# First gate and up products on the un-normalised residual, and the rotary angles moved into the seventh feed-forward iteration

## The chip, the cores and the metric

The kernel runs on one core of a Trainium2 chip. The metric is the device time of one execution in microseconds. Before the change three runs took 1138.46, 1139.51 and 1139.93 us, a median of 1139.51 us. In the text PE is TensorE, ACT is ScalarE, DVE is VectorE, POOL is GpSimd and SP is SyncE, whose queue issues the weight loads.

## The reference, cut to what matters

A first block (a mixer of a linear-attention part and a recurrent part, then a gated feed-forward part) is followed by a second block (retention, stick-breaking attention, and a retrieval of 16 of 16384 experts in each of 8 heads for each token, at whose start and end rows of two big tables are gathered). There are 256 tokens of width 1024. The change touches the step from the first mixer's output to the feed-forward part of the first block:

```
h = h + mixed @ w_out                       # residual, (256, 1024)
hn = h * rsqrt(mean(h*h) + EPS) * ffn_norm_w # one factor for each token, one weight for each channel
gate, up = split(hn @ w_gate_up)            # 1024 -> 2 x 2816
h = h + (silu(gate) * up) @ w_down          # 2816 -> 1024
```

It also moves the reduction of the rotary angles (position times inverse frequency, brought into -pi to pi) that the second block's sine and cosine are made of:

```
ang = positions * inv_freq
cos = cos(ang); sin = sin(ang)
```

## The kernel before, in words

Activations stand transposed: a tile `hk(k)` has 128 channels on the partitions and 256 tokens along the free dimension, and k runs over 8 tiles. Weights come in units of 128 x 1024 words (512 KB), loaded by SP's queue into a ring of 16 slots (L409 and the lines before it); a load waits until the unit that stood in its slot has been used. Every matrix product of this part is made of three matmuls in a rounded format. A weight unit is split by ACT into a high part (`whi`, L1004) and by DVE into a rest that is written over the slot (`ring_lo`, L1484). The operand is split likewise, `xhi` by ACT (L1029) and `xlo` by DVE (L1504). A product is then high times high (L437), high times rest (L440), and rest times high (L454 or L465/L466).

Each engine has its own list of instructions, in an order written out by hand; they meet at semaphores only. How far ahead the weights are split is set by `Lookahead`: at most six units (`WS`) are split and unused at any time, and both ACT and DVE call `take` and `fill` at the same points of their lists. In the feed-forward loop iteration j splits, by these rules, the gate and up units of iteration j+2 at its end, and the down unit of j-1 at the start.

The order around the change. `residual` takes the four pairs of output-weight units `U_wo`; PE fills four banks of PSUM in turn. When a pair's products are done, DVE adds the bank to `hk(k)` (L1531), for two tiles k in each of four steps, ACT squares the tile (L1013), and DVE adds squares up (L1498). Between these steps ACT and DVE split the pairs of weights that the lookahead lets in: the last output pair after step 0, gate 0 and up 0 after step 1, gate 1 and up 1 around step 3. PE then runs `sums("n1", (4, 10))`: four matmuls on constants that keep it busy, the sum of squares over channels (L493, L496), and ten more on constants (L431). ACT makes the factor of each token as the exponential of minus half a logarithm (`root`, L1018, and `inv_root`, L1023), DVE multiplies every `hk(k)` by the weight and the factor into `xn` (L1511, in `normed`), ACT rounds it (L1029), and DVE makes the rest (L1504). The first pair of products, `gemm(..., fresh="n1")` for gate 0 and up 0, goes tile by tile with these.

After `normed` DVE computes the angles (L1724 to L1733) and then runs the loop over j = 0 to 21 of the feed-forward part: it splits weights, multiplies gate, its sigmoid (ACT, L1187) and up (L1770, L1772), makes the rest of the product (L1774), and, with what time is left, adds up the modulation vector of the second block on DVE itself (`ada_part`, L1744 and L1747): three units in each of iterations 0 to 4 and two in each later one, with a transposition and a reduction (L1752, L1757) in iteration 9. PE in iteration j multiplies gate j and up j and then, from j = 2, the down product of j-2. In each of its gate and up products it waits for the rest of the weight unit (`rest_of`) after the sixteen matmuls on the high part. Banks of PSUM go round by a counter: four of them in `residual`, three (`ring[0] = [0, 1, 2]`) in the feed-forward loop; `bank()` waits for the reader of whatever stood in the bank. ACT needs the angles only in iteration 12.

Of the kernel before, what the change touches and what calls it, by code (L numbers as in the profile page):

```python
# [129 lines left out]
def build(nc, xT, vecs, cst, decay, pos, w_in, w_out, w_gu, w_down, ada, w_in2, w_out2, w_q, w_iv, w_sv, w_rv, subk, lru_w,  # L130
          peer, out):
    ctx = ExitStack()
    with ctx:
# [5 lines left out]

        with nc.sbuf_tensor("ring_lo", [128, SLOTS * 1024], F32R) as ring_lo, \  # L140
                nc.sbuf_tensor("skip0", [128, 2 * 1024], F32), \
                nc.sbuf_tensor("skip1", [128, 12 * 1024], F32), \
                nc.sbuf_tensor("ahi", [128, 4 * T], F32R) as ahi, nc.sbuf_tensor("alo", [128, 4 * T], F32R) as alo:
            pass
        ring_sb = sb("ring_sb", SLOTS * 1024)
# [46 lines left out]
        xk = lambda k: one_(xn, k)  # L192
        hi_of = lambda k: one_(xhi, k)
        lo_of = lambda k: one_(xlo, k)
        ah_of = lambda j: one_(ahi, j % 4)
        al_of = lambda j: one_(alo, j % 4)
        kc = lambda k: slice(k * 128, (k + 1) * 128)
# [112 lines left out]
        def rest_of(u):  # L310
            return LOV.at(u)
# [23 lines left out]
        posi = arena[:, 13 * 1024:13 * 1024 + T].bitcast(I32)  # L335
        accm, acct, x1s = arena[:, 2 * 1024:8 * 1024], blk(9, 3 * 1024), blk(6, 2048)
        sgm = [arena[:, i * T:(i + 1) * T] for i in range(4)]
        sub = [subk_sb[:, 0:1024], subk_sb[:, 1024:2048]]
        r1, r2 = one_(rstd, 0), one_(rstd, 1)
        rq2, rk2, sbq, sbk, rv, sv, rgs = (blk(i) for i in range(7))  # L340
# [71 lines left out]
        def pe(e):  # L412
# [29 lines left out]
            def gemm(us, name, until, mid=None, fresh=None):  # L442
                b = bank(until)
                where[name] = b
                if fresh is not None:
                    for u in us:
                        e.wait_ge(*HI.at(u))
                    for k in range(KD):
                        for i, u in enumerate(us):
                            o = one_(pb[b], i)  # L450
                            product(o, u, kc(k), k, hi_of, lo_of, k == 0 and i == 0, True, (fresh, k) if i == 0 else False)
                            if k == 0:
                                e.wait_ge(*rest_of(u))
                            mm = e.matmul(o, lo_w(u)[:, kc(k)], hi_of(k), start=False, stop=k == KD - 1, skip_group_check=True)  # L454
                            if k == KD - 1:
                                mm.then_inc(*USED.up(u))
                    return
                for i, u in enumerate(us):
                    o = one_(pb[b], i)
                    e.wait_ge(*HI.at(u))  # L460
                    for k in range(KD):
                        product(o, u, kc(k), k, hi_of, lo_of, k == 0, False)
                    e.wait_ge(*rest_of(u))
                    for k in range(KD - 1):
                        e.matmul(o, lo_w(u)[:, kc(k)], hi_of(k), start=False, stop=False)  # L465
                    e.matmul(o, lo_w(u)[:, kc(KD - 1)], hi_of(KD - 1), start=False, stop=True).then_inc(*USED.up(u))  # L466
                    if i == 0 and mid is not None:
                        mid()

            def gemm_tok(us4, name, until, mid=None):  # L470
                bs = [bank((until[0], (until[1], tile))) for tile in range(2)]
# [152 lines left out]
                    e.matmul(pb[b][:, :], c_("ones"), half(sq, hp), start=True, stop=True).then_inc(*PH.up(("hn", hp)))  # L624

            residual(U_wo, "wo", VN, hg_norm)
            sums("n1", (4, 10), (AN, ("n1", "ln")))

            def fold_sums(half_):

# [9 lines left out]
            for i in range(4):  # L640
                bank((VN, ("dn", 2 * i + 1)), 4 + i)
            for j in range(NF):
                gemm([U_gate[j], U_up[j]], ("gu", j), (VG, ("glu", j)), fresh="n1" if j == 0 else None)
                if j < 2:
                    continue
                k = j - 2
                u = U_dn[k]
                e.wait_ge(*HI.at(u))
                e.wait_ge(*rest_of(u))
                e.wait_ge(*GHI.at(k))  # L650
                e.wait_ge(*GLO.at(k))
                for n in range(8):
                    o = one_(pb[4 + n // 2], n % 2)
                    product(o, u, kc(n), k, ah_of, al_of, k == 0 and n % 2 == 0, True)
                    mm = e.matmul(o, lo_w(u)[:, kc(n)], ah_of(k), start=False, stop=False, skip_group_check=True)  # L655
                mm.then_inc(*USED.up(u))
# [339 lines left out]
        def act(e):  # L996
# [41 lines left out]
            def residual(us8, name, between):  # L1038
# [5 lines left out]
                for i in range(4):  # L1044
# [3 lines left out]
                    for j in range(2):  # L1048
                        e.wait_ge(*VN.at((name, 2 * i + j)))
                        square({"wo": "n1", "wo2": "n3"}[name], 2 * i + j)  # L1050
                    split(new[1:])
                    if i < 2:
                        split(la.fill())
# [116 lines left out]
                        e.activation(hi_of(k), one_(eb, k), ACT.Copy).then_inc(*XHI.up(("wo", k)))  # L1170

            residual(U_wo, "wo", hg_norm)
            root("n1")
            inv_root("n1")
            x_hi("n1")
# [3 lines left out]
            for j in range(NF + 2):  # L1179
                if j < NF:  # L1180
                    take([U_gate[j], U_up[j]])
                    s = sgm[j % 4]
                    e.wait_ge(*USED.at(U_up[j]))
                    if j >= 4:
                        e.wait_ge(*GLO.at(j - 4))
                        e.wait_ge(*GHI.at(j - 4))
                    e.activation(s, one_(pb[where["gu", j]], 0), ACT.Sigmoid).then_inc(*AG.up(("sg", j)))  # L1187
                    e.wait_ge(*VG.at(("glu", j)))
                    if j >= 4:
                        e.wait_ge(*USED.at(U_dn[j - 4]))  # L1190
# [287 lines left out]
        def dve(e):  # L1478
# [21 lines left out]
            def normed(name, scale, rs, shift=None):  # L1500
# [12 lines left out]
                        low(k - 1)  # L1513
                low(KD - 1)

            def residual(us8, name, between, gate=None):
                us = [us8[2 * i:2 * i + 2] for i in range(4)]
                nm = {"wo": "n1", "wo2": "n3"}[name]
# [4 lines left out]
                for i in range(4):  # L1523
# [3 lines left out]
                    for j in range(2):  # L1527
# [5 lines left out]
                            e.scalar_tensor_tensor(out=hk(k), in0=o, scalar=gate(k), in1=hk(k), op0=MUL, op1=ADD).then_inc(*VN.up((name, k)))  # L1533
                        if k:
                            part(nm, k - 1)
                    split(la.fill() if i < 2 else new)


# [174 lines left out]

            residual(U_wo, "wo", hg_norm)
            normed("n1", lambda k: vc("ffn", k), one_(rstd, 0))


            ang, kk_, rr_ = cosT[:, :], one_(stdt, 0), one_(stdt, 1)
# [2 lines left out]
            c2 = float(np.float32(round((2 * math.pi - c1) * 2 ** 21) / 2 ** 21))  # L1721
            c3 = 2 * math.pi - c1 - c2
            PI_ = 3.1415925
            e.tensor_scalar(ang, ang, c_("invf"), None, MUL).then_inc(*VR.up("ang0"))  # L1724
            e.wait_ge(*VR.at("ang0"))
            e.tensor_scalar(kk_, ang, 1.0 / (2 * math.pi), MAGIC, MUL, ADD).then_inc(*VR.up("ang1"))
            e.wait_ge(*VR.at("ang1"))
            e.tensor_scalar(kk_, kk_, -MAGIC, None, ADD).then_inc(*VR.up("ang2"))
            e.wait_ge(*VR.at("ang2"))
            for i, cc in enumerate((c1, c2, c3)):  # L1730
                e.scalar_tensor_tensor(out=ang, in0=kk_, scalar=-cc, in1=ang, op0=MUL, op1=ADD).then_inc(*VR.up(("ang3", i)))
                e.wait_ge(*VR.at(("ang3", i)))
            e.tensor_scalar(ang, ang, PI_, -PI_, MIN, MAX).then_inc(*VR.up("ang"))  # L1733

            def ada_part(n):
                k, c = ada_kc(n)
# [26 lines left out]
            for j in range(NF + 2):  # L1765
                if j < NF:
                    take([U_gate[j], U_up[j]])
                    s, b = sgm[j % 4], where["gu", j]
                    e.wait_ge(*AG.at(("sg", j)))
                    e.tensor_tensor(s, one_(pb[b], 0), s, MUL).then_inc(*VG.up(("silu", j)))  # L1770
                    e.wait_ge(*VG.at(("silu", j)))
                    e.tensor_tensor(s, s, one_(pb[b], 1), MUL).then_inc(*VG.up(("glu", j)))  # L1772
                    e.wait_ge(*GHI.at(j))
                    e.tensor_tensor(al_of(j), s, ah_of(j).bitcast(F32), SUB).then_inc(*GLO.up(j))  # L1774
                for n_ in ada_at[j]:
# [4 lines left out]
                        sums_of_32(0)  # L1780
                if 2 <= j < NF:
                    take([U_dn[j - 2]], 1)
                if j == 14:
                    e.wait_ge(*AR.at("sinh"))
                    e.tensor_tensor(rr_, rr_, rr_, MUL).then_inc(*VR.up("rr"))
# [591 lines left out]
```

## Time and profile before

| | us |
|---|---|
| median of three runs | 1139.51 |
| lowest and highest | 1138.46, 1139.93 |
| the profiled execution's own time | 1137.43 |
| its span in the trace | 1135.5 |
| PE busy | 1018.7 (90%) |
| DVE busy | 850.7 (75%) |
| ACT busy | 419.9 (37%) |
| POOL busy | 289.9 (26%) |

All times of the trace are counted from the start of the span. The first block runs to about 330 us, the first product of the second begins at 334.9 us, POOL's first gathers fall at about 460 us, and from about 480 us to the end the gather of expert rows keeps the DMA engines at 0.9 or more of their time. A row of a timeline gives the start of an instruction, its duration, its engine and line, what it writes and reads, how many like it follow each other without a gap (xN, the duration then covering all), and in brackets how long the engine stood idle before it and what released it. Matmuls overlap in the pipeline: one of 256 columns is listed with 0.28 us, and the next starts 0.12 us later.

### The profile page before, as it was taken

How to read it: one execution, taken by the hardware profiler on the slowest of the kernel's cores; microseconds unless marked ns; L12 is line 12 of the kernel's file. 1: busy time of each engine (PE TensorE's matmuls, PEld its weight loads, DVE VectorE, ACT ScalarE, POOL GpSimd, SP SyncE). 2: the span in 40 equal slices, each digit the busy share in tenths (PEclk: the TensorE clock that was granted, in tenths of full speed). 3: DMA queues.
4: the chain of work that ended last, by engine and by line, in shares of the span. 5: the costliest groups of instructions: out<-in, count | busy, mean ns of one | idle time of the engine just before them, and what ended most of it. 6: DMA issues, size and time to landing. Idle time of an engine off the chain costs nothing.

```text
span 1135.5 us, 14403 instructions
## 1 busy us (share of the span) xinstructions
PE 1018.7 (90%) x5146; PEld 711.0 (63%) x5146; DVE 850.7 (75%) x1789; ACT 419.9 (37%) x839; POOL 289.9 (26%) x262
## 2 busy tenths in 40 slices
PE   7999999999999999999999998787867887767896
PEld 7999999999998877966655554233323333223342
DVE  6988699999867984686797776776776677677555
ACT  5646544445356654352322231221221122122121
POOL 0000000000000000144555544444444444445440
PEclk9999999999999999999999999989999999998999
DMA  9633479889828334599999999999999999999995
GB/s 358 223 136 106 149 256 360 329 302 334 308 77 326 138 112 154 224 381 421 422 420 420 422 420 421 422 421 421 421 422 422 421 422 421 422 421 422 420 422 215
DMA packets 68183, 378.61 MB, mean 333 GB/s; under 512 B 7568, under 2 KB 7952, under 8 KB 35600
## 3 DMA queue, kind: packets, MB, share of 16 engines
q0 software_dynamic: 37152, 268.45, 57.0%
q1 hardware_dynamic: 29808, 106.09, 25.4%
q10 hardware_dynamic: 1152, 3.15, 0.8%
q8 instruction: 42, 0.69, 0.3%
q14 instruction: 29, 0.24, 0.1%
HBM read 376.61 MB, written 1.05 MB: 333 GB/s over the span
## 4 chain that ended last, share of the span: by engine, by line
PE 51%; DMA 32%; DVE 11%; ACT 3%; issue 2%; SPq 0%; POOL 0%; DVEq 0%; ACTq 0%; POOLq 0%
DMA ring_sb<-in_peer,idsb 32%; PE pb L437 8%; PE pb L440 8%; PE pb L940 7%; PE pb L943 7%; PE pb L465 5%; DVE ring_lo L1484 2%; PE pb L894 2%; DVE ring_sb L2179 2%; PE pb L655 2%; PE pb L880 2%; PE pb L819 1%; PE pb L466 1%; PE pb L484 1%; PE pb L482 1%
## 5 line engine op out<-in xcount | busy, mean ns | idle before, releaser
L2179 DVE CUSTOM_DVE_ANT_0 ring_sb<-ring_sb,arena 128x1024 f32<-128x1024 f32 x138 | 168.8, 1224 | 73.5 <-DMA ring_sb<-in_peer,idsb 72.2
L940 PE MATMUL pb<-ring_sb,arena 128*128 128x512 f32 x276 | 153.5, 639 | 74.0 <-ACT arena L1418 74.0
L2280 POOL DMA_INDIRECT ring_sb<-in_peer,idsb x136 | 155.8, 1146 | 213.0 <-PE pb L943 190.2
L437 PE MATMUL pb<-xhi,whi 128*128 128x256 f32 x704 | 178.8, 289 | 2.9 <-DVE arena L1913 2.0
L2280 POOL DMA_INDIRECT arena<-in_peer,idsb x38 | 41.6, 1094 | 539.6 <-DVE idsb L2070 475.0
L440 PE MATMUL pb<-xlo,whi 128*128 128x256 f32 x704 | 175.8, 285 | 0.2
L1413 ACT ACTIVATE arena<-arena 128x4 f32<-128x4 f32 (+2 forms) x77 | 15.7, 205 | 432.2 <-DVE arena L2179 432.1
L1484 DVE TENSOR_TENSOR ring_lo<-ring_sb,whi 128x1024 fp32r<-128x1024 f32 x126 | 147.5, 1217 | 11.2 <-ACT whi L1004 11.1
L943 PE MATMUL pb<-ring_sb,arena 128*128 128x512 f32 x276 | 148.8, 622 | 0.0
L940 PEld LDWEIGHTS pb<-ring_sb,arena 128*128 128x128 f32 x276 | 52.0, 200 | 146.6 <-issue 145.5
L437 PEld LDWEIGHTS pb<-xhi,whi 128*128 128x128 f32 x704 | 134.7, 191 | 6.9 <-issue 3.2
L440 PEld LDWEIGHTS pb<-xlo,whi 128*128 128x128 f32 x704 | 134.8, 191 | 2.6 <-issue 1.4
L1004 ACT ACTIVATE whi<-ring_sb 128x1024 fp32r<-128x1024 f32 x126 | 125.3, 1047 | 9.8 <-DMA ring_sb<-in_w_down 8.7
L943 PEld LDWEIGHTS pb<-ring_sb,arena 128*128 128x128 f32 x276 | 55.7, 202 | 72.0 <-issue 72.0
L1418 ACT ACTIVATE arena<-cs,arena 128x128 f32<-128x128 f32 x256 | 83.2, 391 | 19.4 <-DVE arena L2185 19.1
L2179 DVE CUSTOM_DVE_ANT_0 whi_rows<-whi_rows,arena 128x1024 f32<-128x1024 f32 x39 | 47.7, 1224 | 46.9 <-DMA whi_rows<-in_peer,idsb 46.9
L465 PE MATMUL pb<-xhi,ring_lo 128*128 128x256 f32 x546 | 78.3, 283 | 0.1
L465 PEld LDWEIGHTS pb<-xhi,ring_lo 128*128 128x128 f32 x546 | 71.1, 192 | 0.3 <-DVE ring_lo L1484 0.3
L2179 DVE CUSTOM_DVE_ANT_0 arena<-arena 128x1024 f32<-128x1024 f32 x38 | 46.5, 1223 | 23.9 <-DMA arena<-in_peer,idsb 23.5
L940 PE MATMUL pb<-arena 128*128 128x512 f32 x76 | 41.5, 629 | 22.1 <-ACT arena L1418 22.1
L440 PE MATMUL pb<-alo,whi 128*128 128x256 f32 x208 | 58.2, 285 | 0.8 <-DVE alo L1699 0.8
L437 PE MATMUL pb<-ahi,whi 128*128 128x256 f32 x208 | 58.5, 286 | 0.0
(393 smaller groups left out, 1781.8 us busy)
## 6 DMA issues: line engine op xcount, KB each, us to landing
ring_sb<-in_ada SPq DMA_DIRECT2D x48, 512.0 KB, 5.5
ring_sb<-in_w_gu SPq DMA_DIRECT2D x44, 512.0 KB, 6.8
ring_sb<-in_w_in SPq DMA_DIRECT2D x38, 512.0 KB, 7.7
ring_sb<-in_w_down SPq DMA_DIRECT2D x22, 512.0 KB, 5.9
ring_sb<-in_w_out SPq DMA_DIRECT2D x16, 512.0 KB, 3.5
ring_sb<-in_w_q SPq DMA_DIRECT2D x8, 512.0 KB, 4.0
whi_rows<-in_w_q SPq DMA_DIRECT2D x6, 512.0 KB, 9.3
ring_sb<-in_peer,idsb POOLq DMA_INDIRECT x136, 27.2
```

What stands on the lines that cost most here:

```text
L437: e.matmul(o, hi_w(u)[:, c], xh(k), start=start, stop=False, skip_group_check=skip)
L440: e.matmul(o, hi_w(u)[:, c], xl(k), start=False, stop=False, skip_group_check=skip)
L465: e.matmul(o, lo_w(u)[:, kc(k)], hi_of(k), start=False, stop=False)
L655: mm = e.matmul(o, lo_w(u)[:, kc(n)], ah_of(k), start=False, stop=False, skip_group_check=True)
L880: mm = e.matmul(pb[b][:, j * 128:(j + 1) * 128], slot(u)[:, kc(k)], xk(k)[:, tile * 128:(tile + 1) * 128], start=k == 0 and j == 0, stop=k ...
L940: mm = e.matmul(pb[4 + 2 * tile][:, :], dgr[col % 8], o[:, 1024:1536], start=begin, stop=end)
L943: e.matmul(pb[5 + 2 * tile][:, :], dgr[col % 8], o[:, 1536:2048], start=begin, stop=end).then_inc(*PU.up(("row", col)))
L1004: e.activation(hi_w(u), slot(u), ACT.Copy).then_inc(*HI.up(u))
L1418: e.activation(dgr[col % 8], c_("ident"), ACT.Copy, scale=ae[:, col:col + 1]).then_inc(*AD.up(("dg", col)))
L1484: e.tensor_tensor(lo_w(u), slot(u), hi_w(u).bitcast(F32), SUB).then_inc(*LOV.up(u))
L2179: e.tensor_tensor_reduce(o, o, h2t[tile], 1.0, 0.0, MUL, ADD, aa[:, col:col + 1]).then_inc(*VD.up(("dot", col)))
L2280: e.indirect_dma_start(rows_at[s], None, peer, bass.IndirectOffsetOnAxis(ap=idsb[:, col:col + 1], axis=0)).then_inc(s_row[s], 16)
```

## The change: what it does

- The residual tile times the norm's weight, without the tokens' factors, is rounded by ACT into a new tile `hh_of(k)` right after its square, and DVE makes its rest in `hl_of(k)` (`first_rest`). Both tiles stand in parts of `arena` that are free at that time.
- PE multiplies gate 0 and up 0 with these (`gemm_ahead`): first the sixteen matmuls of gate 0 on the high part, tile by tile; then the sum of squares, whose constant matmuls are dropped (`(0, 0)` for `(4, 10)`); then the rest of gate 0, and up 0.
- DVE multiplies the bank of both by the tokens' factors into `gu0`, and sigmoid and products of iteration 0 read that. `normed` and the split of `xn` stay, for iteration 1 and later ones; iteration 1 is now the one that goes tile by tile (`fresh`).
- ACT splits gate 2 and up 2 before the root, DVE after `normed`, around the multiplication into `gu0`; both did it in iteration 0.
- The angles are computed at the end of DVE's iteration 6.

```diff
+            def gemm_ahead(us, name, until, of, between):
+                b = bank(until)
+                where[name] = b
+                for i, u in enumerate(us):
+                    o = one_(pb[b], i)
+                    e.wait_ge(*HI.at(u))
+                    for k in range(KD):
+                        product(o, u, kc(k), k, hh_of, hl_of, k == 0, True, (of, k) if i == 0 else False)
+                    e.wait_ge(*rest_of(u))
+                    if i == 0:
+                        between()
+                    for k in range(KD):
+                        mm = e.matmul(o, lo_w(u)[:, kc(k)], hh_of(k), start=False, stop=k == KD - 1, skip_group_check=True)
+                    mm.then_inc(*USED.up(u))
...
             residual(U_wo, "wo", VN, hg_norm)
-            sums("n1", (4, 10), (AN, ("n1", "ln")))
...
-                gemm([U_gate[j], U_up[j]], ("gu", j), (VG, ("glu", j)), fresh="n1" if j == 0 else None)
+                if j == 0:
+                    gemm_ahead([U_gate[0], U_up[0]], ("gu", 0), (VG, "gu0"), "h1",
+                               lambda: sums("n1", (0, 0), (AN, ("n1", "ln"))))
+                else:
+                    gemm([U_gate[j], U_up[j]], ("gu", j), (VG, ("glu", j)), fresh="n1" if j == 1 else None)
...
                         square({"wo": "n1", "wo2": "n3"}[name], 2 * i + j)
+                        if name == "wo":
+                            k = 2 * i + j
+                            e.activation(hh_of(k), hk(k), ACT.Copy, scale=vc("ffn", k)).then_inc(*XHI.up(("h1", k)))
...
             residual(U_wo, "wo", hg_norm)
+            split(la.fill())
             root("n1")
...
-                    e.wait_ge(*USED.at(U_up[j]))
+                    if j:
+                        e.wait_ge(*USED.at(U_up[j]))
+                    else:
+                        e.wait_ge(*VG.at("gu0"))
...
+            def first_rest(k):
+                e.wait_ge(*XHI.at(("h1", k)))
+                e.scalar_tensor_tensor(out=hl_of(k), in0=hk(k), scalar=vc("ffn", k), in1=hh_of(k).bitcast(F32), op0=MUL,
+                                       op1=SUB).then_inc(*XLO.up(("h1", k)))
...
                         if k:
                             part(nm, k - 1)
+                            if name == "wo":
+                                first_rest(k - 1)
+                    if name == "wo" and i == 3:
+                        first_rest(7)
                     split(la.fill() if i < 2 else new)
...
             normed("n1", lambda k: vc("ffn", k), one_(rstd, 0))
+            ahead = la.fill()
+            split(ahead[0:1])
+            e.wait_ge(*USED.at(U_up[0]))
+            rs = one_(rstd, 0).unsqueeze(1).broadcast_to([128, 2, T])
+            e.tensor_tensor(v3(gu0, T), v3(pb[where["gu", 0]][:, :], T), rs, MUL).then_inc(*VG.up("gu0"))
+            split(ahead[1:2])
...
+                if j == 6:
+                    angles()
```

## Rows read from the trace of the kernel before

**Rows 1.** The page: busy time of PE, and the chain that ended last.

```profile
PE 1018.7 (90%) x5146; PEld 711.0 (63%) x5146; DVE 850.7 (75%) x1789; ACT 419.9 (37%) x839; POOL 289.9 (26%) x262
PE 51%; DMA 32%; DVE 11%; ACT 3%; issue 2%; SPq 0%; POOL 0%; DVEq 0%; ACTq 0%; POOLq 0%
```

**Rows 2.** Stretches of the loop: length, busy PE, PEld, DVE, ACT, POOL, clock, DMA.

```profile
200.00:220.00 20.00, 20.00 (x169) 20.00 (x168) 18.70 (x22) 8.34 (x13) 0.00 (x0) 1.00 0.93 337
...
280.00:300.00 20.00, 20.00 (x169) 20.00 (x168) 16.89 (x20) 10.01 (x13) 0.00 (x0) 1.00 0.91 327
```

**Rows 3.** Timeline of PE from the sum of squares to iteration 1's end.

```profile
135.40 0.67 PE L493 MATMUL pb<-sq,cs 128*128 128x256 f32 x2
...
136.77 2.39 PE L431 MATMUL pb<-cs 128*128 128x128 f32 x20
139.23 0.36 PE L437 MATMUL pb<-xhi,whi 128*128 128x256 f32 x1
...
145.40 0.28 PE L437 MATMUL pb<-xhi,whi 128*128 128x256 f32 x1
...
151.04 0.28 PE L466 MATMUL pb<-xhi,ring_lo 128*128 128x256 f32 x1
```

**Rows 4.** Timeline of ACT: weight splits, root, and a later rounding with a pointer operand.

```profile
124.08 1.99 ACT L1004 ACTIVATE whi<-ring_sb 128x1024 fp32r<-128x1024 f32 x2
...
136.97 0.47 ACT L1018 ACTIVATE stdt<-pb,cs 128x256 f32<-128x256 f32 x1
137.47 0.42 ACT L1023 ACTIVATE rstd<-stdt 128x256 f32<-128x256 f32 x1
...
334.23 0.91 ACT L1031 ACTIVATE xhi<-xn,small 128x256 fp32r<-128x256 f32 x2 [0.71 <-DVE xn L1511]
```

**Rows 5.** Timeline of DVE in the four steps of the residual.

```profile
122.97 0.75 DVE L1531 TENSOR_TENSOR hT<-hT,pb 128x256 f32<-128x256 f32 x2 [2.39 <-PE pb L533]
125.22 2.36 DVE L1484 TENSOR_TENSOR ring_lo<-ring_sb,whi 128x1024 fp32r<-128x1024 f32 x2 [1.50 <-ACT whi L1004]
...
134.49 0.42 DVE L1531 TENSOR_TENSOR hT<-hT,pb 128x256 f32<-128x256 f32 x1 [0.79 <-PE pb L533]
```

**Rows 6.** Timeline of DVE: a bank read, the norm, the angles, a later rest.

```profile
105.36 0.68 DVE L1701 TENSOR_TENSOR arena<-pb,arena 128x512 f32<-128x512 f32 x1
...
138.16 0.88 DVE L1511 SCALAR_TENSOR_TENSOR xn<-hT,vv,rstd 128x256 f32<-128x256 f32 x2
...
144.42 0.35 DVE L1724 TENSOR_SCALAR cosT<-cosT,cs 128x256 f32<-128x256 f32 x1
...
147.05 2.35 DVE L1484 TENSOR_TENSOR ring_lo<-ring_sb,whi 128x1024 fp32r<-128x1024 f32 x2
...
335.57 0.48 DVE L1506 SCALAR_TENSOR_TENSOR xlo<-xn,small,xhi 128x256 fp32r<-128x256 f32 x1
```

**Rows 7.** Timelines: DVE's rests of iterations 3 and 11, PE's first use.

```profile
159.43 3.49 DVE L1484 TENSOR_TENSOR ring_lo<-ring_sb,whi 128x1024 fp32r<-128x1024 f32 x3
...
161.72 1.00 PE L465 MATMUL pb<-xhi,ring_lo 128*128 128x256 f32 x7
...
229.25 3.49 DVE L1484 TENSOR_TENSOR ring_lo<-ring_sb,whi 128x1024 fp32r<-128x1024 f32 x3
...
230.84 1.00 PE L465 MATMUL pb<-xhi,ring_lo 128*128 128x256 f32 x7
```

**Rows 8.** Timeline of PE in the gather: matmuls after long stops.

```profile
706.32 1.10 PE L940 MATMUL pb<-ring_sb,arena 128*128 128x512 f32 x2 [3.64 <-ACT arena L1418]
...
806.86 2.04 PE L940 MATMUL pb<-ring_sb,arena 128*128 128x512 f32 x2 [3.03 <-ACT arena L1418]
808.70 1.77 PE L943 MATMUL pb<-ring_sb,arena 128*128 128x512 f32 x2
...
1070.14 2.05 PE L940 MATMUL pb<-ring_sb,arena 128*128 128x512 f32 x2 [2.82 <-ACT arena L1418]
```

**Rows 9.** The stretch of the stop at 806.86: length, busy PE, clock, DMA.

```profile
805.00:810.00 5.00, 3.14 (x4) 0.68 1.02 423
```

More of the change, by code:

```diff
@@ L141, in build @@
                 nc.sbuf_tensor("skip0", [128, 2 * 1024], F32), \
-                nc.sbuf_tensor("skip1", [128, 12 * 1024], F32), \
+                nc.sbuf_tensor("skip1", [128, 6 * 1024], F32), \
+                nc.sbuf_tensor("hhi", [128, 2048], F32R) as hhi, nc.sbuf_tensor("hlo", [128, 2048], F32R) as hlo, \
+                nc.sbuf_tensor("skip2", [128, 2 * 1024], F32), \
                 nc.sbuf_tensor("ahi", [128, 4 * T], F32R) as ahi, nc.sbuf_tensor("alo", [128, 4 * T], F32R) as alo:
@@ L194, in build @@
         lo_of = lambda k: one_(xlo, k)
+        hh_of = lambda k: one_(hhi, k)
+        hl_of = lambda k: one_(hlo, k)
         ah_of = lambda j: one_(ahi, j % 4)
@@ L337, in build @@
         sgm = [arena[:, i * T:(i + 1) * T] for i in range(4)]
+        gu0 = arena[:, 2 * T:4 * T]
         sub = [subk_sb[:, 0:1024], subk_sb[:, 1024:2048]]
@@ L1186, in act @@
                         e.wait_ge(*GHI.at(j - 4))
-                    e.activation(s, one_(pb[where["gu", j]], 0), ACT.Sigmoid).then_inc(*AG.up(("sg", j)))
+                    e.activation(s, one_(pb[where["gu", j]], 0) if j else one_(gu0, 0), ACT.Sigmoid).then_inc(*AG.up(("sg", j)))
                     e.wait_ge(*VG.at(("glu", j)))
@@ L1723, in dve, with angles @@
             PI_ = 3.1415925
[L1724 to L1733, printed above, removed]
+            def angles():
+                e.tensor_scalar(ang, ang, c_("invf"), None, MUL).then_inc(*VR.up("ang0"))
+                e.wait_ge(*VR.at("ang0"))
+                e.tensor_scalar(kk_, ang, 1.0 / (2 * math.pi), MAGIC, MUL, ADD).then_inc(*VR.up("ang1"))
+                e.wait_ge(*VR.at("ang1"))
+                e.tensor_scalar(kk_, kk_, -MAGIC, None, ADD).then_inc(*VR.up("ang2"))
+                e.wait_ge(*VR.at("ang2"))
+                for i, cc in enumerate((c1, c2, c3)):
+                    e.scalar_tensor_tensor(out=ang, in0=kk_, scalar=-cc, in1=ang, op0=MUL, op1=ADD).then_inc(*VR.up(("ang3", i)))
+                    e.wait_ge(*VR.at(("ang3", i)))
+                e.tensor_scalar(ang, ang, PI_, -PI_, MIN, MAX).then_inc(*VR.up("ang"))
             def ada_part(n):
@@ L1768, in dve @@
                     s, b = sgm[j % 4], where["gu", j]
+                    gate, up = (one_(pb[b], i) if j else one_(gu0, i) for i in range(2))
                     e.wait_ge(*AG.at(("sg", j)))
-                    e.tensor_tensor(s, one_(pb[b], 0), s, MUL).then_inc(*VG.up(("silu", j)))
+                    e.tensor_tensor(s, gate, s, MUL).then_inc(*VG.up(("silu", j)))
                     e.wait_ge(*VG.at(("silu", j)))
-                    e.tensor_tensor(s, s, one_(pb[b], 1), MUL).then_inc(*VG.up(("glu", j)))
+                    e.tensor_tensor(s, s, up, MUL).then_inc(*VG.up(("glu", j)))
                     e.wait_ge(*GHI.at(j))
```

## The prediction

> **What bounds the kernel now.** I read the page first: PE is busy 90% of the span, and the chain that ended last is 51% PE, then 32% DMA [rows 1]. The DMA share of the chain is the gather of the last stage, which can begin only when the chain before it is done, so a microsecond lost or won before it should come through one to one. Next the table by stretches: in the feed-forward loop PE runs without a gap, one matmul each 0.12 us (169 in 20 us), but at 200 us DVE is busy 18.7 of the same 20 us, at 280 us 16.9 [rows 2]. The reader should keep both in mind: whatever moves PE in the loop moves the end, and DVE has little room.
>
> How little is seen by laying DVE's timeline against PE's. PE waits for the rest of a gate unit after sixteen matmuls. The rests of gate 3, up 3 and down 1 start at 159.43 and take 3.49 us, so gate 3 is ready at 159.43 + 1.22 = 160.65, and PE first uses it at 161.72: 1.03 us to spare with 0.04 for the semaphore. In iteration 9 DVE also has its transposition and reduction, and the block with gate 11 starts at 229.25, is ready at 230.47, and PE uses it at 230.84: 0.33 us to spare [rows 7]. From the angles' end to there DVE's timeline has no stop except some 0.5 us in each iteration in which ACT rounds for it (18.7 busy and two to three of these fill the 20 us). So any lateness of DVE before 229 us above a third of a microsecond becomes a stop of PE at gate 11. That is the bound that this change meets.
>
> **PE's part.** Before: the last output matmul is done at 134.45, 0.04 ahead of the add that it releases at 134.49 [rows 5]; sum of squares 135.40 to 136.77, 1.37 us for six matmuls; constants until 139.16; iteration 0 from 139.23 to 145.40, 6.17 us, paced by the split of xn where 48 matmuls at 0.12 are 5.76; iteration 1 done issuing at 151.16 (151.04 + 0.12) [rows 3]. The most that could be won: all but the sum of squares goes between 134.45 and 139.23, 4.78 - 1.37 = 3.4 us, and 0.4 of pacing.
>
> What is late instead is the split of the residual. I walk through it with these steps: an add or part sum on DVE, the next one 0.33 us later (two adds in 0.75, one is 0.42) [rows 5]; a scalar-tensor-tensor 0.48 long, the next 0.40 later (two in 0.88) [rows 6]; a weight split on ACT 1.04 long, 0.95 apart (two in 1.99); ACT's rounding with a pointer operand 0.51 long and 0.40 apart (two in 0.91) [rows 4], a plain square 0.42 and 0.33; a rest of weights 1.22 long, 1.14 apart (two in 2.36 [rows 5], three in 3.49 [rows 7]); 0.03 to 0.05 us for a semaphore. The trace has no copy with a pointer scale. From below it is a plain one (0.33 apart), from above one that has to wait for its whole predecessor (0.51); I take 0.40, the row with a pointer. Four such copies lie on the path, so the bounds are -0.3 and +0.4 us.
>
> - Step 0: adds at 122.97 and 123.30 as now. ACT now does square, copy, square, copy and reaches the last output pair at 124.89 instead of 124.08. DVE's rests start at 126.03 instead of 125.22, and the add of step 1 behind them at 126.03 + 2.28 = 128.31.
> - Step 1: add, part, rest 1, add, part, rest 2: 128.31, 128.64, 128.97, 129.37, 129.70, 130.03. ACT: square 3 at 129.82, copy 3 at 130.15, gate 0 at 130.55; DVE's rests of gate 0 and up 0 from 131.62, step 2 from 133.90.
> - Step 2: 133.90, 134.23, 134.56, 134.96, 135.29, 135.62. ACT's copy 5 starts at 135.74, then gate 1 (136.14), so square 6 is at 137.09.
> - Step 3: add 6 at 136.02 (now 134.49, where PE set it), rest 5 at 136.68, add 7 at 137.08. Copy 6 ends 137.93, rest 6 137.97 to 138.45; copy 7 ends 138.66, rest 7 138.70 to 139.18.
>
> PE's new first product takes its bank by the counter; by my count of `bank()` calls this is bank 2, which step 3 of the residual used last, so PE waits for add 7 too: it stands from 134.45 to 137.54. That costs nothing further, since rest 7 is not there before 139.18. Gate 0 on the high part is through at 139.46, the sum of squares at 140.98, the rest of gate 0 at 141.79, up 0 at 144.67. Iteration 1 goes tile by tile behind xn, which comes in time (below), and ends at 150.43 instead of 151.16. So PE is only 0.7 us ahead, not 3.8.
>
> **DVE's part, which decides.** After step 3 DVE makes the rests of gate 1 and up 1 until 141.38. ACT splits up 1 (138.55), and then by the new fill gate 2 and up 2 (139.50, 140.45), so its root starts at 141.48, 0.5 us behind the sum of squares, and with 0.92 us to the factor's end (136.97 to 137.89) [rows 4] the norm on DVE starts at 142.43 instead of 138.16 [rows 6]: 4.27 us late. These are 3.2 us of eight new rests and about 1.1 of waits for ACT. The norm has the same length, 6.26 us, to 148.69. The angles are gone here: 147.05 - 144.42 = 2.63 us. The product into `gu0` is new, 128 x 512 from a bank, 0.68 long and 0.60 apart by the gate product of that shape [rows 6] (between 0.33, a half-size one, and 0.75). So iteration 0's products are 4.27 - 2.63 + 0.60 = 2.24 us later than now.
>
> Iteration 3: gate 3's rest is ready at 160.65 + 2.24 = 162.89, while PE, 0.73 earlier, would want it at 161.0: it stops about 1.9 us (some of it perhaps already at down 0) and goes on at 162.93, 1.2 us behind today's 161.72. In iteration 6 the angles come back on DVE, 2.63 us: lateness 4.87 from there. Nothing on DVE absorbs it, as it has no idle time until gate 11, which becomes ready at 230.47 + 4.87. PE is then 4.87 - 0.33 = 4.5 us behind today, with a second stop of 3.2 us (bounds: 4.0 and 5.1 with the copy's bounds and those of `gu0`). After it DVE gains on PE (an iteration is 8.64 on PE, (230.84 - 161.72) / 8 [rows 7], and DVE's busy share falls to 16.9 of 20 [rows 2]), so no more is lost, and nothing is given back: PE is without a gap there already.
>
> The dropped constants (fourteen matmuls) and the later loads cost nothing: SP's loads behind `ada` units shift with DVE, and so does who needs them. In total +4.5 us: the profiled execution 1137.43 + 4.5 = 1141.9, and, as that execution lay 2.1 below the median of the runs, the median 1139.51 + 4.5 = 1144.0.
>
> **A rule of the skill against this change.** In the gather PE stands 2.2 to 4.0 us 27 times, and after 11 of these its pairs of matmuls take up to 2.04 instead of 1.10 us, as at 806.86 after 3.03 us, but not at 706.32 after 3.64 [rows 8]; in the 5 us around 806.86 the granted clock is 0.68, so for a part of them 1.2 and not 2.4 GHz [rows 9]. The dropped constants were what filled PE before the norm. The Trainium skill (TensorE: Matmul & The Clock Gate, "What's actually happening") says that the slow clock is the default and activity releases it. By that rule a stop here can cost more than its length, which is the first rival.
>
> **Rivals.** (1) The clock falls in a stop. There are two new ones of about 3.1 and 3.2 us. The price, from rows 8: the two pairs start 808.70 - 806.86 = 1.84 us apart and the second lasts 1.77 instead of 1.02, together 1.7 us. In the first stop it delays the sum of squares by up to 1.7, of which 0.5 is covered by ACT: +1.2. In the second it goes to the end in full: +1.7. So 1145.2 to 1146.9. For it: 11 of 27; against it: PE is denser here than in the gather.
> (2) DVE's lateness is partly hidden: it decides only at gate 3 (+1.2), and not at gate 11. For it: DVE has two `ada` units and not three in an iteration from 5 on, and gains on PE; against it: 0.33 us to spare at gate 11. 1140.8.
> (3) The other side: the residual's split finds cover, because PE's waits are the ones that set the end before 150 us, and DVE catches up. If DVE's rests run in its present idle time in the residual (2.39, 1.50, 0.79 us [rows 5]), the norm is hardly late, the angles' leaving gives DVE 2.6 us, and PE keeps 0.7 to 3.4 us: 1138.8 to 1136.1. It decides if the norm starts before about 139 us. Against it: idle time in front of a wait on ACT is lengthened by ACT's copies, not filled.
>
> **Chances.** My case 0.50, (1) 0.22, (2) 0.14, (3) 0.14, of which 0.09 is the full gain. A measurement of this kernel can tell 0.2%, 2.3 us. Slower by more: 0.50 + 0.22 = 0.72. Faster by more: 0.09. Within: 0.14 + 0.05 = 0.19. The range is 1140.6 to 1146.9: from case (2) to case (1), leaving out (3).
>
> **What would show it.** Right: PE idle about 3 us before the first new product, released by DVE's add; the norm's first instruction on DVE at about 142.4; stops of PE of 1.9 us in all up to iteration 3 and about 3 us in iteration 11, both released by the rests; the angles at about 207 us. Wrong: the norm at 139 to 140, or no stop at gate 11.

## The result, and the profile after

The changed kernel took 1146.03 us (median of six runs, 1145.14 to 1147.94), the kernel before, run beside it, 1138.99 us: 7.0 us slower by the two medians. The ratio is 1.0066 with a 95% interval of 1.0055 to 1.0077; here and in the table below it is taken over all executions and not from the two medians, so it can differ a little from their quotient. One of the ten executions of run e10 below, at 1432.07 us with a mean granted clock of 0.655 where its others had 0.97 to 0.98, is left out of its comparison. The forecast was 1144.0 us, 4.5 slower, in a range of 1140.6 to 1146.9. The direction and the place where DVE makes PE stop were those forecast; one term of the sum, the clock, was put at zero and is worth about 2.5 us.

The page of the changed kernel, to be held against rows 1:

```profile
span 1143.4 us, 14366 instructions
PE 1025.3 (90%) x5118; PEld 712.8 (62%) x5118; DVE 854.7 (75%) x1798; ACT 423.0 (37%) x847; POOL 289.0 (25%) x262
PE 42%; DMA 32%; DVE 17%; ACT 5%; issue 4%; POOL 0%; SPq 0%; DVEq 0%; ACTq 0%; POOLq 0%
```

Fourteen matmuls on constants are gone (28 fewer instructions on PE), and PE is busy for longer all the same, 1025.3 for 1018.7 us. The chain that ended last has 17% of DVE in it where it had 11, and 42% of PE where it had 51: over part of the span it has gone over to DVE.

PE's timeline in the changed kernel, with its stops:

```profile
137.67 0.36 PE L442 MATMUL pb<-hhi,whi 128*128 128x256 f32 x1 [3.32 <-DVE hT L1566]
...
139.44 0.41 PE L445 MATMUL pb<-hlo,whi 128*128 128x256 f32 x1
139.65 0.41 PE L442 MATMUL pb<-hhi,whi 128*128 128x256 f32 x1
...
164.23 1.10 PE L470 MATMUL pb<-xhi,ring_lo 128*128 128x256 f32 x7 [1.34 <-DVE ring_lo L1514]
...
237.03 1.47 PE L470 MATMUL pb<-xhi,ring_lo 128*128 128x256 f32 x7 [2.92 <-DVE ring_lo L1514]
238.29 0.41 PE L471 MATMUL pb<-xhi,ring_lo 128*128 128x256 f32 x1
```

The three stops are where the prediction had them: before the first new product, released by DVE's add (L1566, which frees the bank), at gate 3 and at gate 11, both released by the rests of the weights (L1514). Their lengths are 3.32, 1.34 and 2.92 us, where the prediction had 3.1, 1.9 and 3.2. The first use of gate 11's rest is at 237.03 for 230.84 [rows 7], 6.19 us later. The rows also show what the forecast left out. At 139.44 two matmuls start 0.21 us apart and last 0.41, where before they had 0.12 and 0.28.

The stretches around the two long stops (length, busy PE, granted clock, DMA share, GB/s):

```profile
134.00:137.00 3.00, 0.35 (x3) 1.00 0.80 236
137.00:140.00 3.00, 2.33 (x14) 0.76 0.26 107
140.00:143.00 3.00, 3.00 (x14) 0.67 0.03 5
...
236.00:240.00 4.00, 2.97 (x15) 0.69 0.73 250
240.00:244.00 4.00, 4.00 (x31) 0.88 0.97 358
```

In both the granted clock falls below 1 just after PE has stood still, so for part of the stretch it is 1.2 and not 2.4 GHz. At gate 3, after 1.34 us, it stays at 1.00.

DVE's timeline in the changed kernel, at the points of rows 6 and 7:

```profile
143.69 0.88 DVE L1541 SCALAR_TENSOR_TENSOR xn<-hT,vv,rstd 128x256 f32<-128x256 f32 x2 [2.50 <-ACT rstd L1046]
...
152.84 0.42 DVE L1816 TENSOR_TENSOR arena<-arena 128x256 f32<-128x256 f32 x1
...
206.65 0.35 DVE L1771 TENSOR_SCALAR cosT<-cosT,cs 128x256 f32<-128x256 f32 x1
...
235.76 3.49 DVE L1514 TENSOR_TENSOR ring_lo<-ring_sb,whi 128x1024 fp32r<-128x1024 f32 x3
```

The norm starts at 143.69 for 138.16 [rows 6], and the block with gate 11's rest at 235.76 for 229.25 [rows 7], 6.51 us late. Less the third of a microsecond that was spare there, this is PE's 6.19.

For the experiments one row sums up all that comes before the gather: POOL's first gather. It starts at 475.48 us in the kernel before (not at about 460, as said further up) and at 482.93 in the changed one (+7.45). Here are the kernel before and then the changed one; each such time is from one profiled execution.

```profile
475.48 1.07 POOL L2280 DMA_INDIRECT arena<-in_peer,idsb  x1 [475.03 <-DVE idsb L2070]
...
482.93 1.08 POOL L2328 DMA_INDIRECT arena<-in_peer,idsb  x1 [482.49 <-DVE idsb L2118]
```

### The profile page after: what moved, and what is told of

It reads as the page before. It is cut to its first block, busy times and chain, and to the rows that moved or that the text cites. A ratio compares the mean times of both kernels' runs of the same rounds, so it can differ in the third digit from the quotient of the medians.

```text
span 1143.4 us, 14366 instructions
## 1 busy us (share of the span) xinstructions
PE 1025.3 (90%) x5118; PEld 712.8 (62%) x5118; DVE 854.7 (75%) x1798; ACT 423.0 (37%) x847; POOL 289.0 (25%) x262
## 4 chain that ended last, share of the span: by engine, by line
PE 42%; DMA 32%; DVE 17%; ACT 5%; issue 4%; POOL 0%; SPq 0%; DVEq 0%; ACTq 0%; POOLq 0%
DMA whi_rows<-in_peer,idsb 25%; PE pb L963 9%; PE pb L966 8%; DVE ring_lo L1514 6%; DMA ring_sb<-in_peer,idsb 5%; PE pb L442 5%; PE pb L445 5%; PE pb L470 3%; PE pb L917 2%; DVE arena L1792 2%; PE pb L903 1%; PE pb L842 1%; PE pb L678 1%; DMA ring_sb<-in_w_down 1%; PE pb L504 1%
## 5 line engine op out<-in xcount | busy, mean ns | idle before, releaser
L963 PE MATMUL pb<-ring_sb,arena 128*128 128x512 f32 x276 | 158.1, 657 | 71.4 <-ACT arena L1448 71.3
L2328 POOL DMA_INDIRECT ring_sb<-in_peer,idsb x136 | 151.1, 1111 | 214.8 <-PE pb L966 192.6
L442 PE MATMUL pb<-xhi,whi 128*128 128x256 f32 x688 | 175.8, 290 | 2.9 <-DVE arena L1961 1.4
L445 PE MATMUL pb<-xlo,whi 128*128 128x256 f32 x688 | 172.5, 285 | 0.2
L1514 DVE TENSOR_TENSOR ring_lo<-ring_sb,whi 128x1024 fp32r<-128x1024 f32 x126 | 147.8, 1220 | 10.7 <-ACT whi L1027 10.7
L966 PE MATMUL pb<-ring_sb,arena 128*128 128x512 f32 x276 | 152.1, 635 | 0.0
L963 PEld LDWEIGHTS pb<-ring_sb,arena 128*128 128x128 f32 x276 | 53.3, 205 | 145.9 <-issue 144.8
L445 PEld LDWEIGHTS pb<-xlo,whi 128*128 128x128 f32 x688 | 132.5, 193 | 2.4 <-issue 1.4
L966 PEld LDWEIGHTS pb<-ring_sb,arena 128*128 128x128 f32 x276 | 57.1, 207 | 74.8 <-issue 74.8
```

The lines of the kernel that those rows point to most:

```text
L442: e.matmul(o, hi_w(u)[:, c], xh(k), start=start, stop=False, skip_group_check=skip)
L445: e.matmul(o, hi_w(u)[:, c], xl(k), start=False, stop=False, skip_group_check=skip)
L963: mm = e.matmul(pb[4 + 2 * tile][:, :], dgr[col % 8], o[:, 1024:1536], start=begin, stop=end)
L966: e.matmul(pb[5 + 2 * tile][:, :], dgr[col % 8], o[:, 1536:2048], start=begin, stop=end).then_inc(*PU.up(("row", col)))
L1514: e.tensor_tensor(lo_w(u), slot(u), hi_w(u).bitcast(F32), SUB).then_inc(*LOV.up(u))
L2328: e.indirect_dma_start(rows_at[s], None, peer, bass.IndirectOffsetOnAxis(ap=idsb[:, col:col + 1], axis=0)).then_inc(s_row[s], 16)
```

## The experiments

Theory A is the prediction's: the new rests and ACT's copies make DVE late, DVE has next to nothing to spare up to gate 11, and PE stops there for it. Each median stands against runs of the kernel before on the same chip.

| run | median, before beside it (us) | difference | ratio, 95% interval | first gather against 475.48 |
|---|---|---|---|---|
| changed kernel | 1146.03, 1138.99 | +7.0 | 1.0066 [1.0055, 1.0077] | +7.45 |
| e1 more DVE work in before | 1140.69, 1137.72 | +3.0 | 1.0020 [1.0010, 1.0030] | +2.37 |
| e2 changed, angles home | 1144.27, 1137.72 | +6.5 | 1.0053 [1.0037, 1.0070] | +5.75 |
| e3 changed, angles in 11 | 1141.79, 1137.72 | +4.1 | 1.0033 [1.0020, 1.0047] | +2.94 |
| e4 changed, units later | 1139.92, 1137.72 | +2.2 | 1.0012 [1.0003, 1.0022] | +1.19 |
| e5 changed, stop filled | 1143.43, 1138.06 | +5.4 | 1.0049 [1.0034, 1.0065] | +5.33 |
| e6 changed, bank 3 | 1143.92, 1138.06 | +5.9 | 1.0052 [1.0036, 1.0067] | +5.70 |
| e7 before, units later | 1138.42, 1138.06 | +0.4 | 1.0004 [0.9995, 1.0014] | +0.42 |
| e8 reordered | 1137.67, 1138.06 | -0.4 | 0.9997 [0.9988, 1.0006] | -0.30 |
| e9 spread | 1137.62, 1138.14 | -0.5 | 0.9996 [0.9987, 1.0005] | -0.93 |
| e10 before, angles in 6 | 1141.65, 1138.14 | +3.5 | 1.0021 [1.0011, 1.0031] | +4.07 |
| e11 spread, four units | 1135.49, 1138.53 | -3.0 | 0.9972 [0.9961, 0.9984] | -2.76 |
| e12 before, angles in 6, early splits | 1138.53, 1138.53 | 0.0 | 0.9999 [0.9990, 1.0008] | +0.15 |

**e1: more work on DVE alone.** In the kernel before, ahead of the angles:

```diff
+            e.wait_ge(*XLO.at(("n1", 7)))
+            for k in range(8):
+                e.tensor_tensor(xk(k), hk(k), hk(0), MUL).then_inc(*VR.up(("more", k)))
+            e.wait_ge(*VR.at(("more", 7)))
```

> The kernel before with eight more multiplications of 128 x 256 on DVE between the norm and the angles (their results are not used). Theory A (DVE's lateness up to gate 11 is what the change pays): eight at 0.33 us and some 0.1 for a semaphore make DVE 2.8 us late, 0.3 of it is spare at gate 11, so the time is 2.4 to 2.6 us above the kernel before, with PE stops of about 1.8 us at gate 3 and 0.7 at gate 11. Rival B (the change pays on PE: its stop, the clock, the dropped constants): DVE's work beside PE is hidden, within 0.5 us of the kernel before.

Measured 3.0 us slower, 2.37 at the first gather. The two stops that appear in PE's timeline, with no part of the change in the kernel:

```profile
163.67 1.10 PE L465 MATMUL pb<-xhi,ring_lo 128*128 128x256 f32 x7 [1.35 <-DVE ring_lo L1484]
...
233.48 1.10 PE L465 MATMUL pb<-xhi,ring_lo 128*128 128x256 f32 x7 [0.28 <-DVE ring_lo L1484]
```

DVE's products of iteration 0 start at 152.29 for 149.32, so the added work makes it 2.97 us late. PE uses gate 11's rest 233.48 - 230.84 = 2.64 us later, which is 2.97 less the 0.33 that was spare: DVE's work beside a PE that is never idle is not hidden. Rival B, that the loss is PE's own, falls as the whole explanation.

**e2 and e3: the place of the angles in the changed kernel.**

```diff
-                if j == 6:
-                    angles()
+            angles()                  # e2: ahead of the loop;  e3: "if j == 11" in the loop instead
```

> The changed kernel with the angles back ahead of DVE's loop. Theory A: DVE's sum of work up to gate 11 is the same, so PE stops longer at gate 3 (about 4 us) and hardly at gate 11 (0 to 0.5), and the end is where the changed kernel's is, within 1 us; if the clock falls after the one long stop as it did after two, 7 above before, else 5.5. Rival C (the angles' new place costs what they take): 2.6 us faster than the changed kernel, 4.4 above before.

> The changed kernel with the angles in DVE's iteration 11 and not 6. Theory A: they leave the stretch that bounds; the stop at gate 11 shrinks from 2.9 to about 0.3 us and the clock has no reason to fall there: 2.6 + 1.5 = 4.1 us faster than the changed kernel, about 2.9 above the kernel before. Rival B: no difference from the changed kernel, 7 above before. Rival C: the same, since the angles still stand in the loop.

e2's stops:

```profile
160.59 0.36 PE L442 MATMUL pb<-ahi,whi 128*128 128x256 f32 x1 [2.42 <-issue]
166.96 1.10 PE L470 MATMUL pb<-xhi,ring_lo 128*128 128x256 f32 x7 [1.36 <-DVE ring_lo L1514]
...
236.88 1.10 PE L470 MATMUL pb<-xhi,ring_lo 128*128 128x256 f32 x7 [0.39 <-DVE ring_lo L1514]
```

The stops move from gate 11 to iterations 2 and 3 (2.42 + 1.36 = 3.8 us), and gate 11's rest is used at 236.88, 0.15 us from the 237.03 of the changed kernel: here the sum of DVE's work up to gate 11 sets that time, wherever the angles stand in it (e10 below shows when it does not). Rival C had e2 at 4.4 us above the kernel before, with 2.6 us won up to there; nearly nothing is won at gate 11, and the first gather gives 5.75. The end is 1.7 us earlier at the first gather, because the stop at gate 11 is 0.39 us and the clock stays at 1.00 from 236 to 248 us. e3 takes the angles out of the bounding stretch; gate 11 is then used at 234.07 after a stop of 0.30:

```profile
234.07 1.10 PE L470 MATMUL pb<-xhi,ring_lo 128*128 128x256 f32 x7 [0.30 <-DVE ring_lo L1514]
```

This is 2.96 us earlier, and at the first gather e3 is 4.5 us earlier; the other 1.5 us are the clock's, which stays at 1.00 here too. The expectation was 2.9 above the kernel before, and the first gather gives 2.94; the median gives 4.1, of which the remaining 1.1 arises in the gather and is not explained. Rivals B and C had put e3 at 7 above.

**e4 and e7: the extra modulation units later, in the changed kernel and in the one before.**

```diff
-            for _ in range(min(48 - n, 2 + (j < 5))):
+            for _ in range(min(48 - n, 2 + (12 <= j < 17))):
```

> The changed kernel with the five extra modulation units of iterations 0 to 4 moved to iterations 12 to 16 (weights' order with them; the transposition falls into iteration 11). Theory A: DVE is 6 us earlier at gate 3 and more at gate 11, both stops and the second fall of the clock vanish, and what is left is PE's own difference at the end of iteration 1, 152.1 against 151.2: about 1 us above the kernel before. Rival B: 4 to 7 us above before, since PE's part is untouched.

> The kernel before with the five extra modulation units in iterations 12 to 16. Theory A: DVE had 0.3 us or more to spare everywhere and PE no stop in the loop, so nothing moves: within 0.5 us of the kernel before. Rival F (the order of the weights' loads, not DVE's time, is what made the changed kernel faster with the same edit): 1 to 5 us faster than before.

In the changed kernel both stops in the loop are gone and 6.3 of 7.45 us with them at the first gather; what is left, 1.19, is close to what PE is behind at the end of iteration 1 (152.23 for 151.16), with the clock's first fall in it. In the kernel before the same edit gains nothing, +0.4 us. So the other order of loads is no gain in itself, and rival F falls; the edit gains in the changed kernel because it takes work off DVE before gate 11.

**e5 and e6: PE's first stop.** In short (e5 has the loop in a function of its own):

```diff
+                b = bank(None, 3)     # e5: ahead of gemm_ahead
+                for _ in range(12):
+                    e.matmul(pb[b][:, 0:128], c_("ones"), c_("ones"), start=True, stop=True, skip_group_check=True)
...
-                b = bank(until)       # e6: in gemm_ahead
+                b = bank(until, 3)
```

> The changed kernel with twelve matmuls on constants (2.9 us) ahead of the first new product, in PE's 3.3 us stop, in a bank that nobody else uses then. Theory A with the clock's term: the clock stays at 2.4 GHz, the sum of squares ends at 141.0 and not at 142.7, the norm on DVE starts at 142.4 and not at 143.7, and the end comes 1.3 us sooner, about 5.9 above the kernel before; the stop at gate 11 and the fall of the clock after it stay. Rival D (the late rests alone make the lateness, the clock has no part): no difference, 7 above before.

> The changed kernel with the first new product in bank 3, free since the residual's first step, and not in the bank of its last step, so that PE starts at 134.5. The rests of tiles 3 to 7 then pace it, in stops of up to 1 us; the last comes at 138.9 as now. Theory A: the bank's wait itself costs nothing, so if the clock holds through the short stops the gain is the 1.3 us of the clock (5.9 above before), and if it falls, none. Rival E (the wait for the bank is on the path): 3 us faster, 4 above before.

e5, first PE, then ACT, then DVE:

```profile
137.47 0.39 PE L447 MATMUL pb<-hhi,whi 128*128 128x256 f32 x1 [0.32 <-DVE hT L1572]
...
141.25 0.45 ACT L1047 ACTIVATE stdt<-pb,cs 128x256 f32<-128x256 f32 x1
...
142.19 0.88 DVE L1547 SCALAR_TENSOR_TENSOR xn<-hT,vv,rstd 128x256 f32<-128x256 f32 x2 [0.89 <-ACT rstd L1052]
```

The norm starts at 142.19, 1.5 us before the changed kernel's, and the first gather comes 2.1 us sooner (1.3 expected). The granted clock no longer falls there. The stretch from 140 to 143 us, where the changed kernel had 0.67, and the last matmul of iteration 1:

```profile
140.00:143.00 3.00, 3.00 (x24) 1.00 0.11 18
...
150.26 0.28 PE L464 MATMUL pb<-xhi,ring_lo 128*128 128x256 f32 x1
```

e6 comes to about the same (norm at 142.08, 1.75 us sooner at the gather, clock 1.00 from 134 to 146). Its PE starts at 134.20, so the wait before it was the bank's, and is then paced by the rests, in stops of at most 0.56 us:

```profile
135.98 0.39 PE L445 MATMUL pb<-hlo,whi 128*128 128x256 f32 x1 [0.54 <-DVE hlo L1548]
137.04 0.39 PE L445 MATMUL pb<-hlo,whi 128*128 128x256 f32 x1 [0.56 <-DVE hlo L1548]
137.74 0.38 PE L442 MATMUL pb<-hhi,whi 128*128 128x256 f32 x1 [0.32 <-ACT hhi L1076]
138.33 0.39 PE L445 MATMUL pb<-hlo,whi 128*128 128x256 f32 x1 [0.21 <-DVE hlo L1548]
```

Rival E asked for 3 us, so the wait for the bank is not on the path by its length. It costs what the clock costs, as it makes one stop of 3.32 us where there would be four of 1.63 in all. Both kernels still stop 2.92 us at gate 11, and the clock still falls there. Rival D falls by these traces and not by the medians: they give 5.4 and 5.9 us for the 7.0 of the changed kernel, and the intervals of the three ratios overlap.

**e10 and e12: the angles alone, and what they had covered.** In the kernel before, the angles go to iteration 6; e12 also splits gate 2 on ACT behind the root and up 2 behind xn's roundings.

> The kernel before with the angles in DVE's iteration 6: one half of the change alone. Theory A: DVE's sum of work up to gate 11 is the same, gate 3 only gets more room: no difference, within 0.5 us. Rival C (the place of the angles costs their length): 2.3 to 2.6 us slower.

> The kernel before with the angles in iteration 6 and, unlike the last run of that kind, ACT's split of gate 2 and up 2 drawn ahead of iteration 0 (gate 2 behind the root, up 2 behind xn's roundings). Theory A': the angles were DVE's work while it waited 2.0 us for these two splits, and moving them alone only opened that wait; with the splits early DVE starts iteration 0 about 2 us sooner, has the angles' 2.6 us to give at iteration 6, and PE stops at most 0.5 us at gate 11: within 1 us of the kernel before. Rival C (angles in iteration 6 cost their length whatever stands before): 2.5 to 3.5 slower, as in the run without the early splits.

e10 missed its expectation of no difference: it is 3.5 us slower by the medians and 2.4 by the ratio (interval 1.3 to 3.5). Its nine executions fall into two groups, five from 1141.6 to 1142.2 us and four from 1139.2 to 1140.0; the trace is one of the slower group, and whether the fall of the clock that it shows is what divides them is not shown. Rival C's 2.3 to 2.6 us fit here. Its DVE and PE, and the stretch around PE's stop:

```profile
146.60 2.36 DVE L1484 TENSOR_TENSOR ring_lo<-ring_sb,whi 128x1024 fp32r<-128x1024 f32 x2 [1.95 <-ACT whi L1004]
...
233.32 1.59 PE L465 MATMUL pb<-xhi,ring_lo 128*128 128x256 f32 x7 [2.18 <-DVE ring_lo L1484]
...
232.00:236.00 4.00, 2.67 (x14) 0.71 0.66 219
```

Without the angles DVE just waits 1.95 us for ACT's split of gate 2, which starts at 145.50, behind a table load of 1.28 us. It comes out 0.45 us earlier (146.60 for 147.05 [rows 6]), and at iteration 6 it pays 2.6. The angles had stood in a wait. e12 starts these rests at 144.49:

```profile
144.49 2.35 DVE L1487 TENSOR_TENSOR ring_lo<-ring_sb,whi 128x1024 fp32r<-128x1024 f32 x2
```

and is as fast as the kernel before, to 0.1%. This also ends rival C, by which the new place costs the angles' length whatever stands before. So moving them is free only together with the earlier splits on ACT. The change makes both moves at once, which is why the sum with 2.63 us off here and 2.63 on there held.

**e8, e9 and e11: a version that beats both.** All three take bank 3 and put the splits of gate 0 and up 0 behind the residual's third step (up 0's rest behind the fourth), so that the last rest of the residual is ready at 137.6 and not 138.9; ACT splits gate 2 and up 2 behind the root and behind xn's roundings. They differ in DVE's loop:

```diff
-            for _ in range(min(48 - n, 2 + (j < 5))):
+            for _ in range(min(48 - n, 2 + (j in (12, 14, 16, 18, 20)))):   # e8, angles in 11
+            for _ in range(min(48 - n, 2 + (j in (7, 15)))):                # e9, angles in 8
+            for _ in range(min(48 - n, 2 + (j in (7, 13, 15, 17)))):        # e11, angles in 8
```

> A version meant to beat both: the changed kernel with the extra modulation units in iterations 12, 14, 16, 18 and 20, the angles in iteration 11, the first product in bank 3, and the splits of gate 0 and up 0 put behind the residual's third step (up 0's rest behind the fourth), those of gate 2 and up 2 on ACT behind the root. Theory A: step 2's add starts at 130.3 and not 133.7, the last rest is there at 137.5, the sum of squares ends at 139, the norm starts at 140.9, iteration 1 ends at about 148.7 against 151.2 in the kernel before, and DVE is early enough at gates 3 and 11: 2.2 to 2.5 us faster than before. Rival G (weights then come too late from the DMA queue, or ACT's splits do): no faster than the version with the later modulation units alone, 1 to 2 above before.

> The reordered version with DVE's loop spread otherwise: three modulation units in iterations 7 and 15 only (two of them fall behind the last products), the angles in iteration 8, where DVE stood 1.0 us in each iteration waiting for PE, so that the transposition of iteration 11 stands alone. Theory A: the lead of 2.4 us that PE had until 250 us is kept to the end of the loop; first gather at 473.1 against 475.5 before, 2.3 us faster than the kernel before. Rival G (the weights' DMA gives the lead back): no faster than the kernel before.

> The spread version with three modulation units in iterations 7, 13, 15 and 17, so that none of them is left for the end of the loop, where two stood ahead of the adds of the down products and gave 1.6 us back. Theory A: PE keeps its lead of 2.35 us through the sum of squares after the loop: first gather at 473.1 to 473.3 against 475.5 before, 2.3 us faster than the kernel before (1.8 faster than the spread version). Rival H (the lead is lost in any case before the gather, or the gather does not pass it on): 0 to 0.7 faster than before.

e8 has PE 2.4 us ahead in iteration 2, as expected (first rest matmuls of gate 2 end at 151.54 for 153.92), and its norm starts at 140.93 (140.9 expected). But it missed its 2.2 to 2.5 us: it is 0.4 us faster, not told apart from the kernel before. It gives 1.15 us back by 265 us, where the angles stand beside the transposition in iteration 11, and the rest at the end of the loop, where DVE is last. e9 cures the first and keeps 2.35 us to 318 us, but it missed its 2.3 us too (0.5 by the medians, 0.93 at the first gather): two units left for the end stand ahead of the adds of the down products, and the sum of squares waits:

```profile
329.49 0.67 PE L513 MATMUL pb<-sq,cs 128*128 128x256 f32 x2 [1.58 <-DVE sq L1536]
```

e11 leaves none there. Its only stops from the residual to the second block's first product:

```profile
135.95 0.39 PE L445 MATMUL pb<-hlo,whi 128*128 128x256 f32 x1 [0.22 <-DVE hlo L1556]
136.67 0.39 PE L445 MATMUL pb<-hlo,whi 128*128 128x256 f32 x1 [0.22 <-DVE hlo L1556]
332.47 0.35 PE L442 MATMUL pb<-xhi,whi 128*128 128x256 f32 x1 [0.54 <-ACT xhi L1054]
...
472.72 1.07 POOL L2341 DMA_INDIRECT arena<-in_peer,idsb  x1 [472.27 <-DVE idsb L2131]
```

1135.49 us, 3.0 faster than the kernel before and, by the differences to it, 10 faster than the changed one. Rivals G and H fall: the weights come in time, and the lead reaches the end. The change can thus be worth 3 us once DVE has room for it. How much of this each of e11's edits brings is not separated, and the later splits of gate 0 and up 0 were not tried in the kernel before; the other two moves gain nothing there (e7, e12).

## Why the prediction was right, and where it was not

**DVE decides, at gate 11: right, shown by e1, e2, e3 and e4.** Forecast: lateness of 4.87 us at the block of gate 11, PE 4.5 behind. Measured: 6.51 and 6.19; of the 1.6 us between the two latenesses of DVE, 1.26 are the clock's and 0.36 a smaller step's, both below. The walk through the residual held to 0.3 us before the clock comes in: add 6 at 135.82 (136.02), the last rest at 138.42 (138.70).

**The clock: the term that was mis-sized.** I put it at zero in my case and gave rival (1) 0.22. Both stops brought it down. The first delays the norm: 143.69 for the 142.43 of the sum, 1.26 us, as rival (1) had priced it (1.2), and e5 takes it away. The second comes after gate 11: 6.19 us late there, 7.77 at the last such use in the loop (327.89 for 320.12), 7.45 at the first gather. That is 1.3 us net (1.7 priced), or 1.5 against e1, e2 and e3, which lose no clock there and are 0.3 us less late at the first gather than at gate 11. Together they are 2.5 us. At the first gather the distance to the forecast is 7.45 - 4.5 = 2.95 us: these 2.5 and the 0.36 of the smaller step. In the medians it is 2.5 (+7.0 for +4.5); the 0.4 us between the two readings are not explained. The outcome is my case plus rival (1) with both stops, which that rival put at 1146.9; it was this rival, with a chance of 0.22, that carried the range up to the measured 1146.03, and my own case, with 0.50, lacked the term. The error was in the odds. By the rows, 11 of 27 stops were followed by slow matmuls, and two stops at such odds, if independent, make at least one fall likely (about 0.65, an estimate). I went below that and called PE's denser work around these two a reason against. The length of the stops is no excuse: of the gather's ten stops of 2.9 us or more only four were followed by slow matmuls.

**PE's own part: half right.** The wait for bank 2 was there, released by DVE's add, and its length cost nothing (e6). But I wrote that it "costs nothing further"; by making one long stop of four short ones it cost the clock's first fall. PE was to be 0.7 us ahead at the end of iteration 1, at 150.43; it was 0.95 behind, at 152.11. That is the same clock: in e5, where it does not fall, PE is done at 150.26 + 0.12 = 150.38.

**A smaller step: DVE absorbs nothing and gains nothing on the way.** DVE's lateness is 3.52 us at iteration 0's products (152.84 for 149.32) and 6.51 at gate 11, so 2.99 more, where the angles are 2.63. The trace of the changed kernel shows 0.24 of the 0.36 us in one place, at 174.25: DVE waits for a down unit's split whose load had come late. The trace lists the queue's loads as waiting for DVE's modulation units (L1792), but that this made the load late is my reading, and no run tests it by itself. "Later loads cost nothing" was wrong by about that much.

**Rivals.** (2), a lateness partly hidden, fell at gate 11. (3), a gain by cover, was wrong for this kernel; e11 gets such a gain, but by other orders on ACT and DVE and not by DVE catching up.

**What stays open.** Median and first gather differ by up to 1.1 us from run to run of this kernel family (e3 +4.07 against +2.94, e4 +2.2 against +1.19). The medians are of several executions and the gather's time is of one. The difference arises behind the first gather; what makes it is not shown, and no run separates it.

## What to carry to other kernels

Before moving work from a stopped PE to DVE, lay the first use of each DVE result against the time it is ready, and find the smallest margin along the whole loop, not next to the edit: here a margin of 0.33 us, at a place 90 us later, made nearly every microsecond of DVE's lateness count. Look at what a moved piece of work stood in: the angles filled a wait, and alone they could not be moved without loss. And look at what a wait does to PE's stops: here four short ones, 1.63 us in all, left the clock alone, and one of 3.32 us cost 1.3 us and more by it. Where a long stop cannot be avoided, price the clock with it.

## What the runs showed of the hardware that was not expected

The clock fell after stops of PE in a dense stretch more readily than the gather's rows suggested. It fell after 3.3 us (changed kernel, e2, e3, e4, with a granted clock of 0.56 to 0.71 from 140 to 143 us), after 2.9 (changed kernel, e5, e6, with 0.59 to 0.74 from 236 to 240) and after 2.18 (e10, with 0.71 from 232 to 236), and not after 2.42 (e2), 1.58 (e9) or 1.35 us (e1), where it stays at 1.00. So it fell after all seven stops of 2.9 us or more, which are two places seen in several kernels, where in the gather it was four of ten. The length alone does not order the shorter ones: after 2.18 it fell and after 2.42 it did not.
